# Attention by pairs of heads on both halves of TensorE's rows and columns, with the search and the mLSTM heads placed anew

**Profiler page.** The page is one execution under the profiler, slowest core; times in us unless marked ns, Lnnn a source line. Parts: engine busy times, 40 slices in busy tenths (PEclk is TensorE's granted clock), DMA queues, the critical chain, the costliest instruction groups (busy, mean ns, idle before and its releaser), DMA issues. The chain is left out here.

```text
span 1196.3 us, 23364 instructions; the slowest of 8 cores (1167.9 to 1196.3 us)
## 1 busy us (share of the span) xinstructions
PE 1158.0 (97%) x8914; PEld 1116.2 (93%) x8914; DVE 780.5 (65%) x1359; ACT 470.9 (39%) x954; POOL 664.1 (56%) x507
## 2 busy tenths in 40 slices
PE   6899999999999999999999999899999999999997
PEld 5899999999999999999999998788998776999997
DVE  5967788878777967788878777647877522322211
ACT  4544454445444444454445444523234422120010
POOL 2589999998997499999998999231000000000000
PEclk9999999999999999999999999999999955999999
DMA  8233332332223122222222241212156600587750
GB/s 251 72 106 107 107 94 87 104 106 72 106 107 112 66 106 107 106 88 90 107 107 74 105 143 70 45 70 88 71 168 235 220 1 7 188 307 273 256 168 21
DMA packets 23728, 141.05 MB, mean 118 GB/s; under 512 B 3214, under 2 KB 4574, under 8 KB 8514
## 3 DMA queue, kind: packets, MB, share of 16 engines
q1 hardware_dynamic: 23618, 139.56, 34.2%
HBM read 137.68 MB, written 1.65 MB: 116 GB/s over the span
## 5 line engine op out<-in xcount | busy, mean ns | idle before, releaser
L623 POOL TENSOR_TENSOR f1w_lo<-f1raw,f1w_hi 128x512 fp32r<-128x512 f32 x224 | 327.0, 1460 | 61.5 <-ACT f1w_hi L481 45.5
L285 PE MATMUL ps<-f1xs_lo,f1w_hi 128*128 128x260 f32 x1248 | 354.2, 284 | 5.3 <-DVE f1ev L703 4.2
L287 PE MATMUL ps<-f1xs_hi,f1w_hi 128*128 128x260 f32 x1248 | 353.2, 283 | 0.0
L286 PE MATMUL ps<-f1xs_hi,f1w_lo 128*128 128x260 f32 x1248 | 352.6, 283 | 0.0
L623 POOL TENSOR_TENSOR f1w_lo<-f1ts,f1w_hi 128x512 fp32r<-128x512 f32 x160 | 229.8, 1436 | 36.5 <-ACT f1w_hi L481 25.9
L285 PEld LDWEIGHTS ps<-f1xs_lo,f1w_hi 128*128 128x128 f32 x1248 | 235.3, 189 | 6.5 <-issue 4.6
L287 PEld LDWEIGHTS ps<-f1xs_hi,f1w_hi 128*128 128x128 f32 x1248 | 235.6, 189 | 0.0
L286 PEld LDWEIGHTS ps<-f1xs_hi,f1w_lo 128*128 128x128 f32 x1248 | 235.5, 189 | 0.0
L285 PE MATMUL ps<-f1h_lo,f1w_hi 128*128 128x260 f32 x704 | 201.5, 286 | 7.6 <-DVE xT L715 7.5
L286 PE MATMUL ps<-f1h_hi,f1w_lo 128*128 128x260 f32 x704 | 200.3, 285 | 0.0
L287 PE MATMUL ps<-f1h_hi,f1w_hi 128*128 128x260 f32 x704 | 199.6, 284 | 0.0
(11 more groups left out here) (344 smaller groups left out, 1618.8 us busy)
## 6 DMA issues: line engine op xcount, KB each, us to landing
f1raw<-in_w_up SPq DMA_DIRECT2D x44, 1024.0 KB, 5.9
w<-in_w_stream SPq DMA_DIRECT2D x28, 1024.0 KB, 6.7
f1raw<-in_w_down SPq DMA_DIRECT2D x22, 1024.0 KB, 5.9
raw<-in_w_stream SPq DMA_DIRECT2D x13, 1024.0 KB, 6.9
f1n_w_next<-in_w_stream SPq DMA_DIRECT2D x7, 1024.0 KB, 6.1
w<-in_w_down SPq DMA_DIRECT2D x6, 896.0 KB, 4.6
xT<-in_x SPq DMA_DIRECT2D x16, 260.0 KB, 11.0
w<-in_w_down SPq DMA_DIRECT2D x3, 1024.0 KB, 4.9
```

The source lines that it names most:

```text
L285: nc.tensor.matmul(out, w_hi, x_lo, start=first, stop=False)
L286: nc.tensor.matmul(out, w_lo, x_hi, start=False, stop=False)
L287: return nc.tensor.matmul(out, w_hi, x_hi, start=False, stop=final)
L623: nc.gpsimd.tensor_tensor(slot(w_lo, j), source(j), slot(w_hi, j).bitcast(F32), ALU.subtract)\
```

**Starting point.**

| what | us |
| --- | --- |
| measured, median of 3 (lowest to highest) | 1198.88 (1191.65 to 1271.23) |
| the profiled execution: its time / span of its slowest core, core 3 | 1198.07 / 1196.3 |
| spans of the other cores | 1167.9 (core 1, mean granted clock 0.984), the rest 1189.2 to 1191.3 (0.962 to 0.964) |
| core 3 busy: PE / DVE / ACT / POOL | 1158.0 / 780.5 / 470.9 / 664.1 |
| core 3, from the first L (947.5) to the end of the last attention job (1030.1) | 82.6 |
| in it: sums with the distances (DVE, 128x1024), exponentials (ACT, 128x1024), copies of T (ACT, 128x1024), each | 1.22, 1.15, 1.01 |

**Reference program.**

```python
x = half_ffn(x, g1, w_up1, w_down1)
aq, ak, av, iq, ik, iw, mq, mk, mv, ig, lf, mo, g_a, g_b = project(rmsnorm(x), w_in)
score = sum_h iw_h * relu(iq_h . ik)           # top 256 of the admitted keys
logits = aq_h . ak * 64**-0.5 - slope_h * dist   # at the chosen keys, -inf elsewhere
attn = softmax(logits) @ av                      # 8 heads of 64
hm = sigmoid(mo) * headnorm(mlstm_chunk(...))    # 4 heads of 128
x = x + (sigmoid(g_a) * (attn @ w_ba) + sigmoid(g_b) * (hm @ w_bb)) @ w_out
x = half_ffn(x, g2, w_up2, w_down2); y = rmsnorm(x)
```

**Change tried.** Two heads make one unit. Their logits are computed together, one head on rows 0 to 63 of TensorE and one on rows 64 to 127 (a second copy of the keys, k_odd, is put there by a DMA), into four banks. O is turned over: the values are the weights now, 64 columns for each head of the pair, and the transposed probabilities stream through, 128 columns; its result needs no transpose behind it, so the jobs Q and QS are gone. The probabilities are divided by their sum before T (a pass of VectorE over 1024 columns), where before the 64 results were divided after O. The jobs are spread between the brm tiles, with logits, exponential and division a unit or more ahead of T and O; these tiles have one bank where they had two. H moves ahead of attention, between gate tiles. The search steps end earlier, at item 13 instead of 15, and the rounds of the sample's search stand by themselves.

```diff
-HEADS = (0, 1, 2, 3, 8, 4, 5, 6, 7)
+UNITS = (0, 1, 2, HA, 3)
+HEADS = (0, 1, 2, 3, 4, 5, 8, 6, 7)
...
-            ring, banks = 0, (0, 1)
+            ring, banks = 0, (0,)
...
-    for j in range(HA + 1):
-        at_ = (N_WIN - 1, 1) if j < HA + 1 else None
-        put(*at_, ("L", HEADS[j], "V"))
-        if j:
-            put(*at_, ("T", HEADS[j - 1], "A"))
-        if j >= 2:
-            put(*at_, ("O", HEADS[j - 2], "V"))
-        if j == 2:
-            put(*at_, ("H", 0, "V"))
-        if j == 3:
-            put(*at_, ("H", 1, "V"), ("rep", 0, "V"))
-        if j == 7:
-            put(*at_, ("QS", 0, "A"))
-    put(N_WIN, 0, ("T", HEADS[HA], "A"), ("O", HEADS[HA - 1], "V"))
-    put(N_WIN, 2, ("O", HEADS[HA], "V"))
-    put(N_WIN + 1, 0, ("Q", 0, "A"))
+    put(15, 1, ("H", 0, "V"))
+    put(16, 0, ("H", 1, "V"))
+    logits = {u: ("L", u, "V" if u == HA else "VV") for u in UNITS}
+    put(N_WIN - 1, 1, logits[0])
+    put(N_WIN, 0, ("rep", 0, "V"))
+    put(N_WIN, 1, logits[1], ("T", 0, "A"))
+    put(N_WIN, 2, ("T", 1, "A"), logits[2], ("O", 0, "V"), ("T", 2, "A"))
+    put(N_WIN, 3, ("T", 3, "A"), logits[HA], ("O", 1, "V"), ("T", 4, "A"))
+    put(N_WIN + 1, 0, ("T", 5, "A"), logits[3], ("O", 2, "V"), ("T", HA, "A"))
+    put(N_WIN + 1, 1, ("O", HA, "V"), ("T", 6, "A"))
+    put(N_WIN + 1, 2, ("T", 7, "A"), ("O", 3, "V"))
...
+    BANKS = [{"L": (2, 3) if x == HA else (2, 3, 4, 5), "T": (6, 7), "O": (1,), "rep": (6, 7), "sum": (2, 3)}.get(
+        name, ((2, 3), (4, 5))[m % 2]) for m, (name, x, _) in enumerate(JOBS)]
...
-    SELECT_AFTER = {("job", "score", 2 * NI - 1): 1, ("job", "rows", 0): 3, ("job", "ends", 0): 3, ("job", "prev", 0): 3,
-                    ("job", "dec", 0): 4, ("tile", 5, 0): 1, ("tile", 5, 1): 1}
-    SELECT_AFTER.update({("tile", 6 + n // 2, n % 2): 1 for n in range(10)})
-    SELECT_AFTER.update({("tile", 11, 0): 1, ("tile", 11, 1): 1, ("tile", 12, 0): 2, ("tile", 12, 1): 1, ("tile", 13, 0): 2,
-                         ("tile", 13, 1): 1, ("tile", 14, 0): 2, ("tile", 14, 1): 1, ("tile", 15, 0): 1, ("tile", 15, 1): 1})
-    SAMPLE_AFTER = {("job", "score", NI - 1): 12, ("job", "score", NI): 2, ("job", "score", NI + 1): 2, ("job", "score", NI + 2): 2}
+    SELECT_AFTER = {("job", "score", 2 * NI - 1): 2, ("job", "rows", 0): 3, ("job", "ends", 0): 4, ("job", "prev", 0): 3,
+                    ("job", "dec", 0): 5, ("tile", 5, 0): 2, ("tile", 5, 1): 1, ("tile", 6, 0): 2}
+    SELECT_AFTER.update({("job", "U", t): 1 for t in range(8)})
+    SELECT_AFTER.update({("tile", 10, 1): 3, ("tile", 11, 0): 1, ("tile", 11, 1): 1, ("tile", 12, 0): 1, ("tile", 12, 1): 1,
+                         ("tile", 13, 0): 1, ("tile", 13, 1): 1})
+    SAMPLE_AFTER = {("job", "score", NI - 1): 16, ("job", "score", NI): 2, ("job", "score", NI + 1): 2, ("job", "score", NI + 2): 2,
+                    ("tile", 5, 0): 1, ("tile", 5, 1): 1, ("tile", 6, 0): 1}
+    SAMPLE_AFTER.update({("job", "U", t): 1 for t in range(8)})
...
+                sp.dma_start(k_odd[DH:P, :], kvT[0:DH, 0:SEQ]).then_inc(dup_k, 16)
...
-                def L(o, i):
-                    if place(i) == 0:
+                def L(o, u):
+                    if u == UNITS[0]:
                         evicted(pe, seg(PAIRS.index(("aq", 1)), 1))
-                        pe.wait_ge(dup_aq, 16)
-                    if i < HA:
-                        q = (aq[0:DH, i // 2] if i % 2 == 0 else aqd[:, i // 2])[:, 0:P]
+                        pe.wait_ge(dup_k, 16)
+                    if u < HA:
                         for a in range(0, SEQ, 512):
-                            last = t_.matmul(o[:, a:a + 512], q, kvT[0:DH, a:a + 512], start=True, stop=True)
+                            for y, keys in enumerate((kvT, k_odd)):
+                                last = t_.matmul(o[:, y * SEQ + a:y * SEQ + a + 512], aq[half_rows(y), u, 0:P],
+                                                 keys[half_rows(y), a:a + 512], start=True, stop=True)
                         return last
                 def T_(o, i):
-                    pe.wait_ge(p_ok, place(i) + 1)
+                    pe.wait_ge(n_ok, place(i) + 1)
                     n = SEQ if i < HA else LS
                     for a in range(0, n, P):
                         w = min(P, n - a)
-                        last = t_.transpose(o[0:w, a:a + P], lg[:, place(i) % 2, a:a + w], ident[:])
+                        last = t_.transpose(o[0:w, a:a + P], logits(i)[:, a:a + w], ident[:])
                     return last
-                def O_(o, i):
-                    pe.wait_ge(freed_a, FREED["A"][JOB["T", i]])
-                    n = NTP if i < HA else PAST // P + 1
-                    pt = PT[:, place(i) % 2]
+                def O_(o, u):
+                    pe.wait_ge(freed_a, FREED["A"][JOB["T", heads(u)[-1]]])
+                    n = NTP if u < HA else PAST // P + 1
                     for k in range(n):
-                        if i < HA:
-                            last = t_.matmul(o[:, 0:DH], pt[:, k], kvtok[:, k, DH:P], start=k == 0, stop=k == n - 1)
-                        else:
-                            p_, v_ = (pt[:, k], vc[:, k]) if k < n - 1 else (pt[0:DEC_SEQ, k], kvtok[0:DEC_SEQ, NTP, DH:P])
-                            last = t_.matmul(o[:, 0:DH], p_, v_, start=k == 0, stop=k == n - 1)
+                        for y in range(2):
+                            if u < HA:
+                                v_, p_ = kvtok[:, k, DH:P], PT[:, y, k]
+                            else:
+                                rows_ = slice(0, P if k < n - 1 else DEC_SEQ)
+                                v_ = vc[:, k] if k < n - 1 else kvtok[rows_, NTP, DH:P]
+                                p_ = PT[rows_, 0, k].rearrange("p (j y q) -> p y j q", y=2, q=DEC_SEQ)[:, y]
+                            last = t_.matmul(o[half_rows(y), 0:P if u < HA else DH], v_, p_, start=k == 0, stop=k == n - 1)
                     return last
...
+                def exponent(i):
+                    u = unit(i)
+                    act.wait_ge(freed_v, FREED["V"][JOB["L", u]] - (heads(u)[-1] - i))
+                    s_.activation(logits(i), logits(i), ACT.Exp, bias=nm[:, i:i + 1], scale=-1.0,
                                   accum_out=sm[:, i:i + 1]).then_inc(p_ok, 1)
+                def L(o, u):
+                    if u == UNITS[0]:
+                        for i in heads(u):
+                            exponent(i)
                 def T_(o, i):
-                    j = place(i)
-                    if j >= 2:
-                        act.wait_ge(job_ok, JOB["O", HEADS[j - 2]] + 1)
+                    at = UNITS.index(unit(i))
+                    ahead = heads(UNITS[at + 1]) if at + 1 < len(UNITS) else ()
+                    turn = heads(unit(i)).index(i)
+                    if turn < len(ahead):
+                        exponent(ahead[turn])
+                    act.wait_ge(job_ok, JOB["T", i] + 1)
+                    if at:
+                        act.wait_ge(job_ok, JOB["O", UNITS[at - 1]] + 1)
                     n = NTP if i < HA else PAST // P
-                    last = s_.activation(PT[:, j % 2, 0:n], o[:, 0:n * P].rearrange("p (k q) -> p k q", q=P), ACT.Copy)
+                    last = s_.activation(PT[:, i % 2, 0:n], o[:, 0:n * P].rearrange("p (k q) -> p k q", q=P), ACT.Copy)
                     if i == HA:
-                        last = s_.activation(PT[0:DEC_SEQ, j % 2, n], o[0:DEC_SEQ, n * P:(n + 1) * P], ACT.Copy)
+                        last = s_.activation(PT[0:DEC_SEQ, 0, n], o[0:DEC_SEQ, n * P:(n + 1) * P], ACT.Copy)
                     last.then_inc(freed_a, 1)
...
+                    if turn == len(heads(unit(i))) - 1:
+                        for later_ in ahead[turn + 1:]:
+                            exponent(later_)
...
+                    if (p, i) == (15, 0):
+                        head_norm(0)
+                        head_norm(1)
...
-                    sample_round()
...
-                def L(o, i):
-                    n, j = SEQ if i < HA else LS, place(i)
-                    if j == 0:
+                def L(o, u):
+                    at = UNITS.index(u)
+                    if at == 0:
                         dve.wait_ge(dist_ok, 1)
-                    if j >= 2:
-                        dve.wait_ge(job_ok, JOB["T", HEADS[j - 2]] + 1)
-                    if i == HA:
+                    if at >= 2:
+                        dve.wait_ge(job_ok, JOB["T", heads(UNITS[at - 2])[-1]] + 1)
+                    if u == HA:
                         dve.wait_ge(freed_v, FREED["V"][JOB["rep", 0]])
-                    dist, by = (S[:], SLOPE[i]) if i < HA else (dm_s[:], slope[:])
-                    v.tensor_tensor_reduce(lg[:, j % 2, 0:n], dist, o[:, 0:n], by, HUGE, ALU.add, ALU.min, nm[:, i:i + 1])\
-                        .then_inc(freed_v, 1)
-                    if j in (1, 2):
-                        head_norm(j - 1)
-                def O_(o, i):
```

(138 more changed lines are left out.)

4 lines of the change are left out of this document (removed).

**After the run.** The edit saved 3.5% of the run time.

| | us |
| --- | --- |
| changed kernel, median (lowest to highest) | 1155.3 (1153.43 to 1156.08) |
| kernel before, beside it, median (lowest to highest) | 1198.88 (1191.65 to 1199.16) |
| ratio, 95% interval | 0.9646 (0.9626 to 0.9665), 43 us less |
| profiled execution of the changed kernel: time / span of its slowest core, core 1 | 1156.08 / 1154.3 |

A forecast was written before the change was run, and what follows sets the result against it. TensorE, always busy and mostly at half clock from first logits to last attention job, was the bound. Attention would fall from 85.6 to about 47 us; allowing for cores losing the clock, 30 us off gives 1168 us, range 1150 to 1186.

The forecast's parts named there:

- TensorE at half clock as the bound: First logits to last attention job: TensorE always busy, 82.6 us in the slowest core, nearly all at half clock.
- The sum: Attention with its eight branch tiles: about 47 us at a mostly full clock against 85.6, about 75 at half clock.
- its last step: Whole kernel: not every core will hold the clock and the slowest counts, so 30 us off.
- the cause it named: Attention: full-array tiles of 1 to 2 us between the jobs, behind which O already ran at full clock before.
- The wait for the single branch bank: Near attention's start: second branch tile waits for its bank behind the first pair's divisions, TensorE idle some 4 to 5 us.
- The prediction's case against itself: Attention: a pair's serialised softmax chain leaves gaps, clock stays at half; with a longer search 1196 us; no separate chance given.
- The search within 3 us either way: Search part: ends earlier but gets extra steps in its own bound stretch, within 3 us either way.

**Why the prediction was right, and where it was wrong.**

**The main cause.** TensorE bounded attention before and ran it at half clock in seven of eight cores: 84.6 us from the first logits to the first tile of attention's branch (the stretch) in a typical core, against 44.4 with the change. Of the 43 us gained (1198.9 to 1155.3, ratio 0.9646, interval 0.9626 to 0.9665), more than half is the clock, and a part of the change that brings it back by itself is O turned over, with the values as weights and 128 columns of probabilities streaming. Put alone into the kernel before, it gave 1174.1 us against 1198.2, with an O that is no shorter at full clock (1.96 us for a head, 1.73 before). All 24 cores of its three executions had a mean clock of 0.983 or more; of the 32 cores of the kernel before beside it, 4 were above 0.97. The rest, some 19 us, is work that overlaps or moved: two heads' logits on both row halves (1.94 us a pair, for 1.97 a head), two heads' O on both column halves (1.90 for 1.73 a head), branch tiles that fill waits, and an earlier end of the search.

**TensorE at half clock as the bound: right, with one reading too large.** The prediction took the 82.6 us of the slowest core as TensorE time at half clock, and core 1 of the same kernel as proof that the same list can run mostly at full. Both held. But of the 28 us by which core 1 ended sooner, 6.7 are the later start of the stretch in the slowest core; the stretch itself took 63.4 us in core 1 and 85.0 in the slowest, 21.6 apart.

**The sum: right in its parts, too careful in its last step.** It had 47 us for attention with its eight branch tiles at a mostly full clock, against 85.6 (85.0 by the start of the first logits), and 44.4 was measured in a typical core. It had 2.2 and 2 us for the logits and O of a pair, and 1.94 and 1.90 came out, which is nearly full overlap, and more than in the short products from which the ratio was taken. Then it took 8 to 9 us off the gain because not every core would hold the clock. Every core did, in all four executions (1153.4 to 1156.1 us). That is the term that was mis-sized: 30 us forecast, 43 measured, 1168 against 1155.3, inside the range of 1150 to 1186.

**Why the clock comes back: the cause it named is not needed.** The step said that full-array branch tiles between the jobs hold the clock up. With all attention jobs put ahead of these tiles the clock was mostly full all the same (a mean of 0.987 or more in every core), and the kernel took 1163.0 us, 10 us more in a typical core, nearly all of it waits for ScalarE and VectorE. With O's halves one after the other besides, it was 1172.7 us, still with 0.984 or more in every core. Only when the logits used one row half, O was turned back and the tiles came last, all three, did most cores stay at half: 1210.5 us. So the tiles are not needed. The runs do not show that they do nothing. In the kernel before, all seven cores that stood at half came back right behind the first branch tile. Core 0, with the last O at half, the tile, the T behind it, and the next O:

```profile
1010.76 3.51 PE L1665 MATMUL ps<-kvtok,PT 128*128 128x64 f32 x16
1014.07 2.23 PE L1471 MATMUL ps<-h_own,w 128*128 128x144 f32 x8
1016.09 1.21 PE L1656 MATMUL ps<-ident_sb,lg 128*128 128x128 f32 x8
1017.14 1.90 PE L1665 MATMUL ps<-kvtok,PT 128*128 128x64 f32 x16
```

With O turned back and the tiles between the jobs the clock was mostly full too (1166.7 us), and there the tiles may be what kept it up. The 47 us counted on a nearly full clock for the tiles' sake alone. The clock came, but the change holds another cause for it, O's turn, which the prediction did not count on; so this part of the fit may be luck.

The Trainium skill, "TensorE: Matmul & The Clock Gate", What's actually happening, says that the clock is set by how busy TensorE has been recently. Taken as the busy time of a profile, this does not fit: the kernel before shows 10.00 us busy of 10.00 at half clock in window after window, and the changed one 9.04 of 10.00 at full clock. What differs is what the instructions were. The measurement decides; which quantity the chip reads, these runs do not show.

**The wait for the single branch bank: right, smaller.** The second branch tile has to wait until its only bank is evicted behind both divisions of the first pair. 4 to 5 us were forecast and 2.6 measured. The two divisions took 0.75 us each and not 1.2, and only the second stood in TensorE's way: the first ran while ScalarE was at the second exponential. The clock does fall behind this wait, and is back 3 to 7 us later. The prediction's case against itself was that gaps in the softmax chain would leave the clock at half, for 1196 us. The gaps came (2.6, 1.5 and 1.2 us), and the clock did not stay at half. The 1196 us are not a sum of stated terms either: 75 us in place of 85.6, and 3 more for the search, give 1191.

**The search within 3 us either way: narrowly missed.** Its earlier end let the first logits start about 3 us sooner in a typical core, and putting the old placement back cost 5 us in a typical core (1160.3 us against 1155.3 in the medians, on different chips). With the old placement TensorE waits 1.2 us for VectorE in front of the mLSTM's heads, and 1.3 us before that.

**Left open.** Turning O back alone in the changed kernel kept the clock mostly full, so the turned O suffices in the kernel before and is not needed beside the other two. Neither the pairing of the logits nor the tiles between the jobs was put alone into the kernel before, and no run undid two of the three. Why a product that loads 128 columns of weights and streams 64 would let the clock stand at half is not shown.

**What to carry to other kernels.**

When a stretch is fully busy on TensorE and the granted clock stands at half, look at the products themselves: here a wait of 2.3 us preceded the fall, but the clock then stayed at half through 60 us and more without a gap. A product that loads 128 columns of weights to stream 64 is worth trying the other way round even where that saves no time at full clock, and products with 64 rows or 64 columns can be paired so that two cost about what one did. The Trainium skill has the turn and the pairing on column halves as one recipe ("TensorEngine Tiling (Array Packing)", When to Use Tiling: swap the stationary and the streaming operand and tile the columns); here it nearly halved O, 3.46 us to 1.90 for two heads. And compare cores over the same stretch: one core of eight that ran the same list at a higher clock took 63.4 us for it and not 84.6, which tells what the clock costs before anything is changed. The difference of the whole spans, 28 us against the slowest core, would have said too much.

**What the runs showed of the hardware.**

- Products on different row halves overlapped even when the program had them two and two and not in turn: the pairs started 0.01 us apart in both orders, and a pair's logits took 1.9 us in both. With the eight products of one column half (16 instructions) ahead of the eight of the other there was no overlap to speak of (3.33 us against 1.97). The Trainium skill, "TensorE: Matmul & The Clock Gate", Step-by-step: what each phase is for, says that matmuls stay in program order and only weight loads are pulled ahead; the starts recorded here are not in that order, and the measurement decides.
- The same instructions can run long at half clock or leave it. In the kernel before, seven cores stood at half for 60 us and more with TensorE busy throughout, and one core with the same instructions left it after some 10 us, for 27 us or so. With O turned, all eight left it.
- A division pass of VectorE over 128x1024 in place took 0.75 us, where the sum with the distances took 1.22.
